# The mLSTM feature sums as two single-pass products of a split tile

## What was changed

For both sums the tile `tm(4)` is first copied to fp32r (`sh`, ScalarE), the remainder is written to `sl` (VectorE), and TensorE multiplies both by the ones in fp32r and accumulates in the same bank. `sh` and `sl` are the tiles in which the H steps hold the split attention weights. The ScalarE copies are in T.0 and T.5, the VectorE subtractions in T.1 and T.5, the matmuls in T.1 and T.5 as before.

```diff
@@ _build
-    t_a = sig("s_t_a", T=lambda h, s: {3: [(h, "sq0")], 4: [(h, "sq1")], 6: [(h, "ln"), (h, "R")]}.get(s, []))
-    t_d = sig("s_t_d", T=lambda h, s: {0: [(h, "add")], 2: [(h, "c0"), (h, "c1")], 4: [(h, "sq")],
+    t_a = sig("s_t_a", T=lambda h, s: {0: [(h, "sh")], 5: [(h, "ch")], 3: [(h, "sq0")], 4: [(h, "sq1")], 6: [(h, "ln"), (h, "R")]}.get(s, []))
+    t_d = sig("s_t_d", T=lambda h, s: {0: [(h, "add")], 1: [(h, "sl")], 5: [(h, "cl")], 2: [(h, "c0"), (h, "c1")], 4: [(h, "sq")],
@@ ScalarE
             elif kind == "T":
                 h, s = a
-                if s == 3:
+                if s in (0, 5):
+                    e.wait_ge(*t_d.at(h, "sq" if s else "add"))
+                    act(sh[:, 0:512], tm(4), ACT.Copy).then_inc(t_a.sem, 1)
+                elif s == 3:
@@ VectorE
                     e.tensor_tensor(t4, h0, h1, ALU.add).then_inc(t_d.sem, 1)
+                elif s in (1, 5):
+                    e.wait_ge(*t_a.at(h, "ch" if s == 5 else "sh"))
+                    low(sl[:, 0:512], t4, sh[:, 0:512]).then_inc(t_d.sem, 1)
                 elif s == 2:
@@ TensorE
-                if s == 1:
-                    e.wait_ge(*t_d.at(h, "add"))
-                    mm(bank(7), ones[:, :], tm(4)).then_inc(t_p.sem, 1)
-                elif s == 5:
-                    e.wait_ge(*t_d.at(h, "sq"))
-                    mm(bank(7), ones[:, :], tm(4)).then_inc(t_p.sem, 1)
+                if s in (1, 5):
+                    e.wait_ge(*t_d.at(h, "cl" if s == 5 else "sl"))
+                    mm(bank(7), onesr[:, :], sh[:, 0:512], True, False)
+                    mm(bank(7), onesr[:, :], sl[:, 0:512], False, True).then_inc(t_p.sem, 1)
```

## The computation

```python
def layernorm32(x, eps):
    x32 = x.astype(jnp.float32)
    xc = x32 - jnp.mean(x32, axis=-1, keepdims=True)
    return xc * lax.rsqrt(jnp.mean(xc * xc, axis=-1, keepdims=True) + eps)
...
    h = mlstm_chunkwise(heads(q), heads(k) * (M_HEAD_DIM ** -0.5), heads(v_pre), log_i, log_f)
    h = layernorm32(h, LN_EPS).transpose(0, 2, 1, 3).reshape(bsz, seqlen, M_WIDTH)
    return (jax.nn.sigmoid(o_pre.astype(jnp.float32)) * h * head_g).astype(q_pre.dtype)
```

## Baseline

| what | value |
|---|---|
| median of 3 runs | 1918.7 us (1918.05 to 1920.92) |
| the profiled execution, its own time | 1917.96 us |
| its span | 1916.1 us |
| TensorE (PE) busy | 1892.6 us, 99% of the span |
| VectorE (DVE) busy | 1019.6 us, 53% |
| ScalarE (ACT) busy | 794.5 us, 41% |
| mean granted TensorE clock | 0.996 |
| granted clock from 8.00 to 12.00 us | 0.64 |
| TensorE idle, all of 590 to 810 us | one wait of 0.7 us |
| TensorE reaches the second sum of head 1 at | 668.75 us |
| matmuls of `tm` with `ones` (two records for each of 8 sums) | 16, 591 ns each |

### One profiled run, no edit

The page is one execution under the profiler, slowest core; times in us unless marked ns, Lnnn a source line. Parts: engine busy times, 40 slices in busy tenths (PEclk is TensorE's granted clock), DMA queues, the critical chain, the costliest instruction groups (busy, mean ns, idle before and its releaser), DMA issues.

```text
span 1916.1 us, 21280 instructions
## 1 busy us (share of the span) xinstructions
PE 1892.6 (99%) x8718; PEld 1559.7 (81%) x8718; DVE 1019.6 (53%) x1283; ACT 794.5 (41%) x1060; POOL 227.7 (12%) x257
## 2 busy tenths in 40 slices
PE   9999999999999999999999999999999999999997
PEld 7888888878888788888888888888878888888885
DVE  4444443347354666664344444655565777774335
ACT  5423222236444566442232222555564444443234
POOL 2000001201300111130000022100004100000212
PEclk9999999999999999999999999999999999999998
DMA  4432322342241322423323223322113323233231
GB/s 159 157 108 88 99 99 98 103 149 93 77 138 61 98 88 87 144 88 99 99 89 109 91 96 100 121 67 67 67 44 110 100 88 109 89 98 104 96 110 55
DMA packets 51937, 188.98 MB, mean 99 GB/s; under 512 B 6568, under 2 KB 6824, under 8 KB 50944
## 3 DMA queue, kind: packets, MB, share of 16 engines
q1 hardware_dynamic: 46512, 166.09, 26.1%
q0 software_dynamic: 4176, 19.82, 3.0%
q10 hardware_dynamic: 1152, 1.71, 0.2%
HBM read 179.18 MB, written 11.03 MB: 99 GB/s over the span
## 4 chain that ended last, share of the span: by engine, by line
PE 95%; DVE 2%; ACT 2%; issue 1%; DMA 0%; DVEq 0%; ACTq 0%
PE psum L1721 95%; ACT at L798 1%; DMA wraw<-in_w_ffn 0%; PE psum L2103 0%; DVE x L1130 0%; ACT wh L798 0%; DVE wl L1136 0%; DVE at L1485 0%; DVE sl L1136 0%; ACT L794 0%; DVE bst L1231 0%; DVE az L1133 0%; ACT tm L798 0%; DVEq L379 0%; DVE al L1136 0%
## 5 line engine op out<-in xcount | busy, mean ns | idle before, releaser
L1721 PE MATMUL psum<-xh,wh 128*128 128x512 f32 x1760 | 694.6, 395 | 3.0 <-DVE xl L1133 2.7
L1721 PE MATMUL psum<-xh,wl 128*128 128x512 f32 x1760 | 685.8, 390 | 0.0
L1721 PE MATMUL psum<-xl,wh 128*128 128x512 f32 x1760 | 685.8, 390 | 0.0
L1136 DVE TENSOR_TENSOR wl<-wraw,wh 128x1024 fp32r<-128x1024 f32 (+1 forms) x314 | 401.1, 1285 | 402.7 <-ACT wh L798 401.7
L798 ACT ACTIVATE wh<-wraw 128x1024 fp32r<-128x1024 f32 (+1 forms) x314 | 325.6, 1047 | 367.6 <-PE psum L1721 363.9
L1721 PEld LDWEIGHTS psum<-xh,wh 128*128 128x128 f32 x1760 | 330.8, 188 | 80.5 <-issue 12.0
L1721 PEld LDWEIGHTS psum<-xl,wh 128*128 128x128 f32 x1760 | 330.9, 188 | 69.8 <-issue 2.9
L1721 PEld LDWEIGHTS psum<-xh,wl 128*128 128x128 f32 x1760 | 330.8, 188 | 69.3
L1583 POOL TENSOR_TENSOR ssq<-x 128x512 f32<-128x512 f32 x5 | 5.2, 1040 | 714.4 <-DVE x L1215 454.1
L1721 PE MATMUL psum<-wh,xh 128*128 128x512 f32 (+1 forms) x256 | 88.3, 345 | 0.4 <-ACT zv L798 0.4
L1721 PE MATMUL psum<-wh,xl 128*128 128x512 f32 (+1 forms) x256 | 86.0, 336 | 0.0
(11 more groups left out here) (303 smaller groups left out, 2210.1 us busy)
## 6 DMA issues: line engine op xcount, KB each, us to landing
wraw<-in_w_ffn SPq DMA_DIRECT2D x86, 512.0 KB, 3.2
wraw<-in_w_down SPq DMA_DIRECT2D x44, 512.0 KB, 3.2
wraw<-in_w_up SPq DMA_DIRECT2D x44, 512.0 KB, 3.4
wraw<-in_w_qg SPq DMA_DIRECT2D x28, 512.0 KB, 3.3
wraw<-in_w_att SPq DMA_DIRECT2D x24, 512.0 KB, 3.3
wraw<-in_w_dn SPq DMA_DIRECT2D x22, 512.0 KB, 3.3
wraw<-in_w_zu SPq DMA_DIRECT2D x16, 512.0 KB, 3.3
wraw<-in_w_zv SPq DMA_DIRECT2D x8, 512.0 KB, 3.4
```

The source lines that it names most:

```text
L1136: return e.tensor_tensor(dst, src, hi.bitcast(F32), ALU.subtract)
L1721: return e.matmul(dst, lhsT, rhs, start=start, stop=stop, skip_group_check=skip)
```

## On the chip

Slower: a run takes 2.1% more time than it did.

| | before | after |
|---|---|---|
| median of 4 runs each | 1918.38 us (1917.88 to 1920.92) | 1959.78 us (1958.73 to 1961.51) |
| ratio | | 1.0213, 95% interval 1.0200 to 1.0227 |
| span of the profiled execution (its own time) | 1916.1 us (1917.96) | 1956.9 us (1958.73) |
| TensorE busy | 1892.6 us, 99% | 1898.5 us, 97% |
| mean granted TensorE clock | 0.996 | 0.986 |

What follows compares the result with a forecast made beforehand. The prediction took TensorE, busy 99% of the span and working in program order, to bound the kernel: 1918.7 - 3.4 (shorter sums) + 35.5 (waits) + 8 (clock) = 1958.8 us. It predicted 1958 us, 8 times in 10 between 1947 and 1966.

Steps and rivals of the forecast that it cites:

- The wait and its reason: At the sums, TensorE waits for a ScalarE copy and VectorE subtraction queued in program order, some behind a pair's evacuation.
- six waits: TensorE at the sums: 9.0 us at each of three sums, then 3.6, 3.0 and 1.8 us; together 35.5 us.
- The two short waits: Head 0's second sum, behind ScalarE work and a weight split, 1.8 us; head 1's first, behind a delayed split, 3.0 us.
- the eight shorter sums: TensorE's feature sums: two single passes take 0.45 us, four-byte sums delay the projection 0.87 us; eight give back 3.4 us.
- the strongest way to the other side: All copies and subtractions land before TensorE reaches the sums, so only the saving is left: 1915.3 us; no separate chance.
- five drops of about 1.6 us: TensorE's clock falls to its lower level behind five of the waits, 1.5 to 1.7 us lost each, 8 us together.
- The one drop read before: After TensorE's 2.67 us wait near the start, eight matmuls came 0.42 us apart instead of 0.23: 1.5 to 1.7 us lost.

## Afterwards

### Why the prediction was right

The forecast was 1958 us (1947 to 1966) and slower; measured were 1959.78 us against 1918.38 before. The wait and its reason were right. That the total came so close is in part luck, since the parts missed below offset each other.

**The main cause is TensorE's wait for the low part of the summed tile, and that wait is long because of where the subtraction stands in the order of VectorE and ScalarE.** The prediction had six waits, put at 35.5 us together (its terms add up to 35.4). The trace has six of 8.87, 1.50, 2.77, 8.87, 8.87 and 3.43 us, 35.3 us with what the modelled ends hide. Four of the sums stand in the slot of a projection pair's last product, where the plan (the common list of steps) puts the evacuation of the pair first. Each engine works through its part of the plan in order. Head 1's squared sum was ready at 682.5 us, but was copied by ScalarE from 691.95 on and subtracted by VectorE from 692.69 on, behind an evacuation that began only when TensorE had finished the pair. The two short waits, at head 0's second sum and head 1's first, stood behind ScalarE work and a weight split of VectorE, as the prediction had said (1.8 and 3.0 us forecast). With nothing changed but those four steps put ahead of the evacuation, the kernel took 1926.5 us instead of 1959.8, and the waits shrank from 34.3 to 8.4 us. The Trainium skill, page "TensorE: Matmul & The Clock Gate", section "Architectural detail: the array is 16× 32×32, not 1× 128×128", says that ScalarE and VectorE are strict first-in-first-out. By that rule a ready tile waits behind older work, and the trace agrees, with 9.4 us from ready to the start of the copy.

**The added work itself costs almost nothing.** With the eight copies and subtractions in place and TensorE not waiting for them, the kernel took 1920.3 us against 1918.3 before, a ratio of 1.0005 (0.9996 to 1.0015) that can't be told from 1; between the same two points of the traces TensorE lost 1.6 us. The busy shares (VectorE 53%, ScalarE 41%) were no warning of the 41 us: the cost lay in the place of 1.3 us of work, not in its amount.

**The saving was sized rightly, but alone it doesn't all arrive.** The prediction took 8 x 0.42 = 3.4 us off for the eight shorter sums. A four-byte sum took 0.87 us of TensorE, the pair of single-pass products 0.45 us. With the short products alone, on constant data (which leaves the head sums out) and behind the old waits, the kernel took 1916.9 us against 1918.3, 0.9994 times before (0.9985 to 1.0004). In its trace 2.0 us of the saving are left; 0.9 us went into two new waits for the split of q and k and 0.3 us into one for a weight split. So the strongest way to the other side in the prediction, only the saving left at 1915.3 us, was itself about 1.4 us too good even without the copies. In the changed kernel the long waits let VectorE get ahead: the attention products of heads 2 and 3, which before began a little late behind VectorE, took 1.0 us less. The prediction has no such term. The Trainium skill, page "FP8 and Floating Point Precision", section "TensorE Precision Notes", says that a true FP32 product takes four passes through the array. By that, two passes would save half, and the trace agrees: 0.87 against 0.45 us.

**The clock was right in kind; its parts were off and offset each other.** The prediction added 8 us because TensorE's clock drops to the lower of its two levels after a long wait: five drops of about 1.6 us, read from one near the start of the kernel before. There were four, since the clock stayed full behind the wait of 2.77 us, and they cost 2.75, 2.25, 1.75 and 2.72 us, 9.5 us together. The one drop read before, which began after three products at full speed, said little of how long others last. That these drops cost time beside the waits was tested. With the four longest waits partly filled with matmuls whose results nobody reads, the kernel took 1951.8 us instead of 1959.8, and the granted clock behind three of those waits was 1.00 instead of about 0.5. The same page of the Trainium skill on TensorE, section "What's actually happening", says of the gate that "the default state is throttled, and activity releases the throttle". The trace agrees: the granted clock was 0.50 from 620.5 to 626 us, behind the first wait of 8.87 us, and 1.00 from 628 to 640 us, in dense products.

The sum closes within one execution: -3.4 + 35.3 + 9.5 - 1.0 = 40.4 us, against 40.6 us more that TensorE needed between the same two products around the change. The medians are 41.4 us apart, the forecast 40.1 us. The 0.8 us between traces and medians, and the 2.1 us by which the worth of the filled waits differs between them (5.9 and 8.0 us), are not separated further; waits near the start and the clock behind a later wait differed by 1 to 3 us between single executions.

### What to carry to other kernels

Before a product on the bottleneck engine is made cheaper by work elsewhere, find the place of that work in the other engines' order: what stands ahead of it, and when that is released. Here 3.4 us of matmul time were bought with a dependence on two queues whose next entry was an 8 us evacuation, released by the very engine that then waited. If such a split is wanted, give the copy and the subtraction a slot of their own ahead of the evacuation and well ahead of the product; in a kernel where TensorE is 97 to 99% busy, allow for up to 3 us more for the clock behind each of its idle stretches of 1.7 us or more (the drops seen here cost 1.2 to 2.8 us, and not every such stretch brought one). To judge an edit worth a few microseconds, compare the same stretch in both traces and look at the clock elsewhere before reading the total.

### What the runs showed of the hardware

- The same idle stretch of TensorE gave either clock level. Behind 2.77 us at head 1's first sum the granted clock was 1.00 in the changed kernel. Behind 2.77 us it was 0.66 in the window of 5 us with the sums put first, and behind 2.75 us 0.60 in the window of 4 us with the waits filled. A rest of 2.08 us brought it down once (0.69 over 5.5 us), and rests of 2.07 us left it at 1.00 twice. Behind the wait of 1.70 us for `az` it was 1.00 in three kernels and 0.58, 0.56 and 0.66 in the three others, whose program is the same there.
- The time at the lower clock after an 8.87 us wait varied from 3.57 to 5.70 us within one execution, so its cost varied from 1.75 to 2.75 us.
- A trace that lists no wait can still hold one. Before, none is listed at the attention products of heads 2 and 3, but they start 0.37 us behind the product ahead, where 0.22 us stand without a wait, and 0.05 us behind the end of VectorE's split. With the sum ahead of each of them 0.42 us shorter, waits of 0.45 and 0.44 us stood there.
